# A hybrid decoder layer on eight cores: sample groups of the mixer spread over slots 5, 6, 8 and 9, with issues and loads moved

## The edit

The sample units' third and fourth groups stand a slot later on all engines, with their norms and merges, and the prompt unit that follows a sample unit has its base two slots later instead of one. In the early slots ScalarE, VectorE and GpSimd do the steps of the attention units ahead of the x tile's steps. The x tiles from the fifth on, and the second weight load, wait until the first weight load has landed; some constants are loaded later. In the second stage the loads of x into freed buffers (`ldx`) come 19.0 instead of 8.7 model units after the output projection that frees them, one gain vector of two is loaded later, the first half of a mixer output product (`moa`) is put ahead of the next transposes, and two MLP weight loads go later.

```diff
-    return n + (1 if w[2] < 4 and i and CORES[i - 1][2] == 4 else 0)
+    return n + (2 if w[2] < 4 and i and CORES[i - 1][2] == 4 else 0)
...
 PE_AT
-             "Gs": {0: ("tr",), 1: ("sc",), 5: ("s0",), 6: ("s1",), 7: ("s2",), 8: ("s3",)},
-             "Rs": {0: ("tr",), 2: ("sc",), 5: ("s0",), 6: ("s1",), 7: ("s2",), 8: ("s3",)}}
+             "Gs": {0: ("tr",), 1: ("sc",), 5: ("s0",), 6: ("s1",), 8: ("s2",), 9: ("s3",)},
+             "Rs": {0: ("tr",), 2: ("sc",), 5: ("s0",), 6: ("s1",), 8: ("s2",), 9: ("s3",)}}
 ACT_AT
-              "Gs": {0: ("s0",), 1: ("s1",), 6: ("s2",), 7: ("s3",), 9: ("ns",)},
-              "Rs": {0: ("s0",), 1: ("s1",), 6: ("s2",), 7: ("s3",), 11: ("ns",)}}
+              "Gs": {0: ("s0",), 1: ("s1",), 6: ("s2",), 7: ("s3",), 10: ("ns",)},
+              "Rs": {0: ("s0",), 1: ("s1",), 6: ("s2",), 7: ("s3",), 12: ("ns",)}}
 DVE_AT
-              "Gs": {1: ("turn",), 2: ("mask",), 6: ("s0",), 7: ("s1",), 8: ("s2",), 9: ("s3",), 11: ("gs",)},
-              "Rs": {1: ("turn",), 3: ("mask",), 6: ("s0",), 7: ("s1",), 8: ("s2",), 9: ("s3", "ts")}}
+              "Gs": {1: ("turn",), 2: ("mask",), 6: ("s0",), 7: ("s1",), 9: ("s2",), 10: ("s3",), 12: ("gs",)},
+              "Rs": {1: ("turn",), 3: ("mask",), 6: ("s0",), 7: ("s1",), 9: ("s2",), 10: ("s3", "ts")}}
...
 def act_mixer(act):
-        for n in range(EARLY + 1):
+        for n in range(EARLY):
             act_sq(act, n)
             act_hT(act, n)
+        act_hT(act, EARLY)
+        act_sq(act, EARLY)
...
 def act_slot(act, n):
+        for w, step in steps_at(n, ACT_AT):
+            act_core(act, w, step)
+        if n < len(SLOT):
+            act_early(act, n)
         if n and EARLY + n < 19:
             act_hT(act, EARLY + n)
         if EARLY + n + 1 < 19:
             act_sq(act, EARLY + n + 1)
-        for w, step in steps_at(n, ACT_AT):
-            act_core(act, w, step)
-        if n < len(SLOT):
-            act_early(act, n)
...
 def pool_tile(pool, n):
         if n == 3:
+            pool.wait_ge(*ld_w[0](0))
             load_w(pool, 1)
...
 def sp_mixer(sp):
         for n in range(4, 19):
+            if n == 4:
+                sp.wait_ge(*ld_w[0](0))
             sp.wait_ge(*d_xn(n - 4))
             load_x(n)
-            if n == 6:
+            if n == 7:
                 gains(0)
+            if n == 10:
                 for k in "ps":
                     c(m.caus[k][:], cd["caus_" + k].ap())
...
 def _tail():
             for i in range(4):
                 job("sc", b, i)
+                if first <= i < n:
+                    put("moa", b + 1, i)
                 if i + 1 < n and i + 1 > first:
                     job("m", b + 1, i + 1)
                 if first <= i < n:
-                    job("mo", b + 1, i)
+                    put("mo", b + 1, i)
...
 def _keys():
-            pool += [(t + 0.1, ("up", f)), (t + 0.15, ("up", f + 1))]
+            pool += [(t + (4.0 if f == 6 else 0.1), ("up", f)), (t + (4.1 if f == 6 else 0.15), ("up", f + 1))]
...
-                    key = AT[("xo", b - 2, i)] + 8.7
+                    key = AT[("xo", b - 2, i)] + 19.0
                 sp.append((key, ("ldx", (b, i))))
...
-        sp += [(0.1 + 0.1 * i, ("ldx", (0, i))) for i in range(4)]
+        sp += [((0.1, 1.2, 4.3, 6.3)[i], ("ldx", (0, i))) for i in range(4)] + [(over + 0.4, ("gpostxa",))]
```

More of the change, by code:

```diff
@@ L367, in emit @@
     g_m = sig("g_merged"); g_t = sig("g_step")
-    ld_t = sig("ld_tailconst"); ld_m = [sig("ld_merged%d" % i) for i in range(3)]; ld_r = [sig("ld_resid%d" % i) for i in range(8)]
+    ld_t = sig("ld_tailconst"); ld_t2 = sig("ld_tailconst2"); ld_m = [sig("ld_merged%d" % i) for i in range(3)]; ld_r = [sig("ld_resid%d" % i) for i in range(8)]
     st_x = [sig("st_resid%d" % i) for i in range(8)]; st_h = [sig("st_ffnin%d" % i) for i in range(2)]
@@ L746, in act_early @@
             expcum(act, (u[0], "G", 4))
-        if u[1:] == ("G", 3) and k == 0 and u[0] < 3:
+        if u[1:] == ("G", 3) and k == 2 and u[0] < 3:
             softplus(act, u[0] + 1)
@@ L755, in act_early @@
             expcum(act, (0, "G", 4))
-        if u[1:] == ("R", 3) and k == 5 and u[0] < 3:
+        if u[1:] == ("R", 3) and k == 6 and u[0] < 3:
             decays(act, u[0] + 1)
@@ L948, in dve_slot @@
             dve_chunk(dve, SLOT[n - 1])
-        if EARLY + n <= 19:
-            dve_tile(dve, EARLY + n)
         if n == 8:
@@ L954, in dve_slot @@
             dve_core(dve, w, step)
+        if EARLY + n <= 19:
+            dve_tile(dve, EARLY + n)
         if n < len(SLOT):
@@ L987, in dve_early @@
                 scan(dve, 0, t)
-        k = n - SLOT_OF[_chunks_of((u[0], "G", 3))[0]] - 2
+        k = n - SLOT_OF[_chunks_of((u[0], "G", 3))[0]] - 3
         if 0 <= k < 9 and u[0] < 3:
@@ L1174, in emit @@
                "R": {-6: ("x0",), -5: ("x1",), -2: ("G0",), 1: ("G1",), 6: ("r0",), 8: ("m0",), 10: ("r1",), 12: ("m1",)},
-               "Gs": {0: ("G0",), 10: ("r0",)},
-               "Rs": {-1: ("x0",), 0: ("G0",), 10: ("r0",), 12: ("m0",)}}
+               "Gs": {0: ("G0",), 11: ("r0",)},
+               "Rs": {-1: ("x0",), 0: ("G0",), 11: ("r0",), 13: ("m0",)}}
     def pool_mixer(pool):
@@ L1199, in pool_slot @@
     def pool_slot(pool, n):
-        if EARLY + n + 1 < 19:
-            pool_tile(pool, EARLY + n + 1)
         if n < len(SLOT):
@@ L1206, in pool_slot @@
             pool_core(pool, w, step)
+        if EARLY + n + 1 < 19:
+            pool_tile(pool, EARLY + n + 1)
     def pool_early(pool, n):
@@ L1223, in pool_early @@
             load_w(pool, 9 if UNITS[i - 1][1] == "MK" else 10)
-        if u[1:] == ("R", 3) and k == 3 and u[0] < 3:
+        if u[1:] == ("R", 3) and k == 4 and u[0] < 3:
             midcum(pool, u[0] + 1)
@@ L1517, in _tail @@
         job("k", -1, 0)
+        job("m", 0, 2)
         job("mo", 0, 1)
         job("k", -1, 1)
-        job("m", 0, 2)
+        job("m", 0, 3)
         job("mo", 0, 2)
-        job("m", 0, 3)
+        job("m", 4, 0)
         job("mo", 0, 3)
-        job("m", 4, 0)
         job("m", 1, 0)
@@ L1638, in _keys @@
         for f, t in ((2, AT[("mo", 3, 3)]), (4, AT[("xq", 3, 7)]), (6, AT[("xo", 3, 3)])):
-            pool += [(t + 0.1, ("up", f)), (t + 0.15, ("up", f + 1))]
+            pool += [(t + (4.0 if f == 6 else 0.1), ("up", f)), (t + (4.1 if f == 6 else 0.15), ("up", f + 1))]
         pool += [(AT[("xq", 3, 7)] + 0.3, ("dn", 0)), (AT[("sc", 3, 1)], ("dn", 1)), (AT[("sc", 3, 3)] + 0.2, ("dn", 2)),
-                 (max(AT[("sc", 3, 3)], AT[("vs", NSB - 1)]) + 0.3, ("dn", 3)), (AT[("xo", 4, 0)] + 17.0, ("dn", 4)), (AT[("xo", 3, 3)] + 3.1, ("dn", 5)),
+                 (max(AT[("sc", 3, 3)], AT[("vs", NSB - 1)]) + 0.3, ("dn", 3)), (AT[("xo", 4, 0)] + 17.0, ("dn", 4)), (AT[("xo", 3, 3)] + 4.2, ("dn", 5)),
                  (AT[("xo", 3, 3)] + 6.65, ("dn", 6))]
@@ L2017, in post @@
                 dve.wait_ge(*ld_t("all"))
+            if OUTS[n] == ("xo", 0, 0):
+                dve.wait_ge(*ld_t2("all"))
             if n >= 2:
@@ L2316, in sp_tail @@
                 sp.wait_ge(*p_c(*SLOT[-1]))
-                for n in t2.gpost:
-                    sp.dma_start(out=t2.gpost[n][:], in_=row(gvec[n], 0, D)).then_inc(*ld_t.dma("all"))
+                sp.dma_start(out=t2.gpost["g_post_mix"][:], in_=row(gvec["g_post_mix"], 0, D)).then_inc(*ld_t.dma("all"))
+            elif job[0] == "gpostxa":
+                sp.dma_start(out=t2.gpost["g_post_xa"][:], in_=row(gvec["g_post_xa"], 0, D)).then_inc(*ld_t2.dma("all"))
             elif job[0] == "ldh":
```

## What the kernel has to compute

```python
def layer(x, pos, s_gla, s_ret, mem_k, mem_v, ...):
    h = rmsnorm(x, g_pre_mix)
    z = h @ w_in                       # q, k, v, gates of both branches
    log_alpha = log_sigmoid(ga_low @ w_gla_a2 + b_gla_a) / 16
    o_g, s_gla_new = chunked_decay_linear_attn(gq, gk, gv, log_alpha, s_gla)      # "G" units
    o_r, s_ret_new = chunked_decay_linear_attn(rot(rq), rot(rk), rv, log_gamma, s_ret)  # "R" units
    merged = sigmoid(gate_a) * rmsnorm(o_g) * silu(gr) + sigmoid(gate_b) * groupnorm(o_r) * silu(rg)
    x = x + rmsnorm(merged @ w_mix_out, g_post_mix)
    x = x + rmsnorm(cross_attn(rmsnorm(x, g_pre_xa), mem_k, mem_v, w_xq, w_xo), g_post_xa)
    hf = rmsnorm(x, g_pre_ffn)
    return x + rmsnorm(square(relu(hf @ w_up)) @ w_down, g_post_ffn), s_gla_new, s_ret_new
# the recurrence, S = diag(a) S + k^T v and o = q S, is computed for the prompt in chunks,
# and for the 16 sample sequences with a state of 128 x 256 per head and branch each
```

## The kernel as it stood

| | before |
|---|---|
| median of 3 runs | 1694.02 us (1691.8 to 1696.84) |
| profiled execution, slowest core | 1693.25 us, span 1691.7 us |
| TensorE matmul busy | 1428.6 us, 84% |
| VectorE, ScalarE, GpSimd busy | 745.5, 652.7, 587.8 us |
| TensorE busy, 0 to 60 us | 20.3 us |
| TensorE busy, 95 to 800 us | 547.4 us of 705 |
| TensorE busy, 800 to 1,223 us | 315.1 us of 423 |
| TensorE busy, 1,223 to 1,691 us | 455.2 us of 468 |

### One profiled run, no edit

One profiled execution on the slowest core, in us unless ns is written; L12 is line 12 of the kernel. 1 busy time (PEld: TensorE's weight loads), 2 busy tenths in 40 slices (PEclk: granted clock), 3 DMA queues, 4 the chain that ended last, 5 costly groups with the idle time before them and its releaser, 6 DMA issues.

```text
span 1691.7 us, 29079 instructions; the slowest of 8 cores (1672.9 to 1691.7 us)
## 1 busy us (share of the span) xinstructions
PE 1428.6 (84%) x8809; PEld 783.4 (46%) x8940; DVE 745.5 (44%) x1479; ACT 652.7 (39%) x1286; POOL 587.8 (35%) x813
## 2 busy tenths in 40 slices
PE   2678978988889879998687777677799999999997
PEld 1345545554555545555344444333344444444445
DVE  2456456556556565555245363445330321312302
ACT  3455434444444434544345554354430221302202
POOL 2144454434453455444634435252402002011021
PEclk9889999998999899999899999799999999999998
DMA  9642237030814056439596856657991112021010
GB/s 194 185 94 71 82 55 162 11 110 8 165 55 110 8 106 148 98 89 170 172 184 107 190 110 134 129 100 132 216 180 52 51 33 80 14 63 62 7 63 26
DMA packets 107087, 170.22 MB, mean 101 GB/s; under 512 B 8692, under 2 KB 60916, under 8 KB 106936
## 3 DMA queue, kind: packets, MB, share of 16 engines
q0 software_dynamic: 36496, 61.94, 24.8%
q1 hardware_dynamic: 70440, 106.41, 20.1%
HBM read 183.07 MB, written 47.19 MB: 136 GB/s over the span
## 4 chain that ended last, share of the span: by engine, by line
PE 52%; issue 11%; DVE 9%; POOL 9%; DMA 9%; ACT 7%; SPq 1%; DVEq 1%; POOLq 0%; ACTq 0%
PE ps L2371 14%; PE ps L2348 13%; PE ps L485 12%; DMA xscr<-t 4%; PE ps L1765 2%; DMA t<-xp 2%; PE ps L1791 2%; POOL t L2205 2%; PE ps L490 2%; DMA hscr<-t 2%; DMA t<-cmk 1%; ACT t L902 1%; PE ps L473 1%; DVE t L1021 1%; POOL t L1336 1%
## 5 line engine op out<-in xcount | busy, mean ns | idle before, releaser
L485 PE MATMUL ps<-t 128*128 128x256 bf16 (+1 forms) x2655 | 460.3, 327 | 17.8 <-DVE t L1052 12.5
L485 PEld LDWEIGHTS ps<-t 128*128 128x128 bf16 x2720 | 268.2, 101 | 167.4 <-issue 51.3
L2348 PE MATMUL ps<-t 128*128 128x512 bf16 (+1 forms) x1280 | 241.0, 351 | 12.1 <-DVE t L2021 6.4
L1234 POOL TENSOR_SCALAR t<-t 128x1 f32<-128x1 f32 (+1 forms) x140 | 30.3, 217 | 623.7 <-ACT t L2397 389.4
L2371 PE MATMUL ps<-t 128*128 128x512 bf16 x1062 | 233.5, 379 | 1.4
L2348 PEld LDWEIGHTS ps<-t 128*128 128x128 bf16 x1280 | 116.3, 99 | 134.3 <-issue 15.8
L2371 PEld LDWEIGHTS ps<-t 128*128 128x128 bf16 x1088 | 106.4, 98 | 128.1
L2406 DVE SCALAR_TENSOR_TENSOR t<-ps,t 128x512 bf16<-128x512 f32 (+1 forms) x160 | 97.1, 611 | 125.2 <-ACT t L2384 125.2
L1765 PE MATMUL ps<-t 128*128 128x512 bf16 x521 | 128.2, 399 | 21.7 <-DVE t L2047 11.1
L2384 ACT ACTIVATE t<-ps 128x512 bf16<-128x512 f32 (+1 forms) x160 | 85.0, 533 | 151.6 <-PE ps L2348 137.2
L902 ACT ACTIVATE t<-ps 128x512 f32<-128x512 f32 x136 | 80.7, 593 | 144.5 <-PE ps L485 141.9
(11 more groups left out here) (169 smaller groups left out, 1974.3 us busy)
## 6 DMA issues: line engine op xcount, KB each, us to landing
t<-xp SPq DMA_DIRECT2D x32, 512.0 KB, 8.8
t<-w_inh POOLq DMA_DIRECT2D x8, 2048.0 KB, 18.7
xscr<-t SPq DMA_DIRECT2D x18, 512.0 KB, 7.9
t<-xscr SPq DMA_DIRECT2D x18, 512.0 KB, 4.1
t<-sgla SPq DMA_DIRECT2D x32, 256.0 KB, 10.5
oglas<-t SPq DMA_DIRECT2D x32, 256.0 KB, 2.5
t<-sret SPq DMA_DIRECT2D x32, 256.0 KB, 4.7
orets<-t SPq DMA_DIRECT2D x32, 256.0 KB, 6.4
```

What stands on the lines that cost most here:

```text
L485: mm = pe.matmul(out=bank(b)[:, off:off + w], lhsT=m.hT[:, k, c0 + i * 128:c0 + (i + 1) * 128], rhs=sl[:, k, w0:w0 + w], start=(k == 0), s ...
L2348: mm = pe.matmul(out=up_bank(f)[:, 0:128 * T].rearrange("p (i t) -> p i t", i=T), lhsT=w[:, k, (f % 4) * 128:(f % 4) * 128 + 128], rhs=t3. ...
```

## Measured

New time over old: 0.9867, so faster.

The kernel after takes 1672.2 us, median of its runs, against 1694.2 us: ratio 0.9867, 95% interval 0.9847 to 0.9888. The profiled execution has a span of 1671.6 us on its slowest core, core 5; before, the slowest was core 0 with 1691.7 us. Some executions run slower on one half of the chip; every ratio, and every time but this 1672.2 us, is taken from the undisturbed ones, which have a median of 1671.3 us for the kernel after.

What follows compares the result with a forecast made beforehand. It took the start as bound by loads, the mixer by TensorE, the second stage by queue order: 1694 less 9, 4 and 10, plus 2, gives 1673 us; it predicted 1674, range 1654 to 1692 us.

Steps and rivals of the forecast that it cites:

- the three places: The start, bound by its loads; the mixer, paced by TensorE; the second stage, where the queue's order counts.
- 10 us off: Second stage: later loads of x let stores go out first; 10 us counted, as other waits end close behind.
- Two pieces of the chain: Second stage: the first two of three VectorE waits for MLP input stores, 9.16 and 6.60 us, should go, 15.8 us.
- The piece at the end of the stage: Second stage: the third wait, 10.66 us, stays because the MLP's weight loads fill the DMA engines there.
- 4 us to the spread groups: Mixer: the added slot gives VectorE time for state updates, taking 4 us off TensorE's 12.8 us wait.
- wait for the state casts: Mixer: TensorE's 18.1 us of waits for ScalarE's state casts are mostly the prompt units' and stay.
- 9 us were forecast: Start: the tile shares the DMA engines with one weight load instead of two, taking 9 us off.
- The tile that travels 23.43 us: Start: a chain piece of 23.43 us, said to be the fifth x tile sharing DMA engines with two weight loads.
- TensorE doesn't stand still until 60 us: Start: the prediction claimed that TensorE stands still until about 60 us.
- The 2 us for a last unit: Mixer: the last retention unit and the release of the mixer's buffers come a slot later, plus 2 us.
- The strongest way to the other side: Late gated x tiles and piled-up units add 10 us, second stage gives 4: 1700 us; slower by over 0.3%, chance 0.12.

## Afterwards

### Why the prediction was right, and where its steps missed

The forecast was 1674 us and the time is 1672.2. The direction, the size and the three places were right; the steps inside them were right in the second stage and only in part elsewhere. The largest single cause that was shown is in the second stage: with only the loads of the residual x issued later, that stage took 390.6 us instead of 400.9, and the kernel ran at 0.9939 of its time before, where the whole change has 0.9867.

In that stage the mechanism is the one that was forecast. Loads of x stood on SyncE's queue until the store that frees their buffer had landed, 55.8 us in eight waits on core 0, and held the stores behind them; with the loads later none of the eight is left. The forecast took 10 us off for this; the load's move alone gave 10.3, and the whole change 8.1. The Trainium skill, "DMA: Bandwidth & Descriptors", Anatomy of one DMA — SWDGE (gpsimd) path, says that a semaphore wait of a DMA happens on the issuing sequencer before dispatch, since DMA engines themselves don't wait. The trace agrees: the 55.8 us stand in SyncE's own queue, at the line of the load, until the store had landed. The way to the 10 us was less exact. Two pieces of the chain, in which VectorE waits for stores of the MLP input, were to go. On core 0 they did. On core 5 they were 9.17 and 8.10 us and left one of 14.95. What left the chain on both are the waits for stores of x ahead of them, 48.3 us on core 0. The stage got only 8 us shorter, as other work took their place on the chain. The piece at the end of the stage that was said to stay did stay on core 5, 10.54 us before and 11.26 after; on core 0 it is off the chain.

In the heads of the mixer the forecast gave 4 us to the spread groups, through TensorE's wait for the state updates of the samples, and let its wait for the state casts stay. With the groups spread and nothing else changed, the mixer from the last x transpose to the last projection took 673.3 us against 677.1, so the 4 us were about right for that move by itself. Not all of it went as said: in the whole change the wait for the updates fell from 12.8 to 1.1 us, but that for the casts grew from 18.1 to 27.2. A wait taken away is only in part a gain. The step that failed is what was left out. TensorE also stood 12.5 us in three waits for VectorE's rotary multiplications, which GpSimd's sums for the next head held up. The change moved the sums a slot later, which takes them out of the way, and the base of the last retention unit as well, which brings the rotation back behind the sums: 17.1 us of waits after. With the groups and so the base put back, these waits fell to 0.7 us and the same part of the mixer took 663.0 us, 14.1 less than before. With the groups kept and only the rotation put ahead of the sums in its slot, it took 653.9 us, 23.2 less, and the kernel 1656.2 us. The whole change got 7.0 of that. What it achieved in the heads is the difference of a large gain and a collision, and the forecast had neither; that the 7.0 us lie no further from its 4 is luck.

At the start 9 us were forecast. The measured difference is 6.4 us between the two kernels and 3.9 us between the means of three kernels with the old start and three with the new one, so this term was too large by 3 to 5 us. It was laid to the weight loads alone, and two readings were wrong. The tile that travels 23.43 us isn't the fifth but the eighth: in ScalarE's timeline before, the fifth tile's squares run at 23.71 us, and it is the eighth's that wait until 56.64. And TensorE doesn't stand still until 60 us, but is busy for 20.3 us of them. The new wait holds the fifth tile back, so that its squares run at 33.47 us, while the eighth's come at 50.20. The start is thus a trade. With the waits alone the kernel was no faster, 1700.9 against 1696.2 us, and with the turned order alone the last transpose came at 113.3 us, hardly earlier than the 113.6 to 115.8 us of the old start. The forecast left out that SyncE issued small tables from 15.54 to 32.98 us, on the chain, ahead of the eighth tile. The change puts them behind it; no run tried this alone, so its share of the gain stays open. The Trainium skill, same page, Issuing engines are not separate DMA queues, says that transfers issued from different engines interleave on the same 16 DMA engines. The traces agree: up to 45 us of core 0, SyncE's x tiles took 14.1 us (median) beside two weight loads issued by GpSimd, and 7.9 us after, with the second load held until the first had landed; the two weight loads took 36.2 us (median) before and 28.1 after.

The 2 us for a last unit that ends a slot later can't be seen: the second stage takes 392.8 us with the later base and 395.8 without. The MLP's 2.3 us less were not forecast. The time is lower in the three kernels with the whole of the other changes (465.0, 463.3 and 464.3 us, against 466.6 to 467.6 in the others); no run isolates it. The total was so near because 9 against 6.4, 4 against 7.0, 10 against 8.1, the unseen 2 and the unforecast 2.3 cancel, not because each term was right.

The strongest way to the other side, late tiles and units piling up, did happen in small: the growing cast wait and the returning rotation wait are such piling up. It took from the gain and did not turn it.

### What to carry to other kernels

When steps are timed from two different origins (one from a unit's base, one from the start of a stage), moving one origin can undo what moving the other has brought; look in the new order at who stands ahead of whom in each slot. A change of many moves can hold one that takes back another, so undo one part and read all stretches: here the kernel with the spread groups undone was no slower, and only when the collision beside them was mended were they worth 9 us. Look also at the small loads that stand ahead of an urgent one on the same queue. A load that waits for a store on an in-order queue should be issued when the store has surely landed, not when it could start.

### What the runs showed of the hardware

TensorE's granted clock falls after such a wait, and the work behind it is slower too. Windows of core 0: before the wait and after it in the kernel before (first two rows, wait from about 248.5 to 253.1 us), us, then busy time of PE, PEld, DVE, ACT and POOL, then the clock, the DMA share and GB/s.

```profile
240.00:248.50 8.50, 8.45 (x63) 5.88 (x62) 2.58 (x6) 4.89 (x10) 7.73 (x12) 1.00 0.97 165
253.00:256.50 3.50, 3.43 (x10) 1.40 (x11) 2.75 (x7) 1.50 (x4) 1.59 (x2) 0.55 0.27 49
```

The same around the wait of 5.96 us in the kernel after:

```profile
228.00:236.00 8.00, 7.28 (x52) 4.75 (x49) 2.74 (x7) 2.93 (x8) 4.98 (x11) 1.00 1.06 181
240.00:245.00 5.00, 3.76 (x10) 1.46 (x11) 4.25 (x10) 1.54 (x4) 1.59 (x2) 0.51 0.05 9
```

The clock goes from 1.00, the 2.4 GHz level, to about the 1.2 GHz level (0.55 and 0.51). The eight matmuls of the first chunk behind the wait take 3.38 and 3.57 us, where eight of the same shape take 1.89 us ahead of it. In the kernel after, core 0:

```profile
229.64 1.89 PE L485 MATMUL ps<-t 128*128 128x512 bf16 x8
...
241.24 3.57 PE L485 MATMUL ps<-t 128*128 128x512 bf16 x8 [5.96 <-DVE t L1054]
```

The six such chunks of the two kernels take 3.22 to 3.57 us. So each of these waits costs some 1.3 to 1.7 us beyond its own length, an estimate from these durations. From 256.5 to 260.0 us in the kernel before the clock is 1.00 again. By that, mending the three waits should have given 17.1 us and some 4 to 5 more, and it gave 17.5. TensorE's wait for VectorE on L616 rose from 2.7 to 7.4 us at the same time, which fits the difference; that it is the reason is an inference from the waits, not tested.
